# Hybrid decoder layer on 8 cores: order of the input loads, place of the weights' high halves, opening of the down banks

## What was changed

The rows of x in memory and in SBUF are padded so that the gains take 16 floats instead of 8 and each part begins at a multiple of 64 bytes; the parameters are padded too. The second half of x is issued right after the first, the weight units 1 and 2 once the first half has landed, the parameters once the second half has. The split of unit 1 moves behind all 8 blocks of x on ScalarE and VectorE. High halves of keys are written one step earlier. In the two loops that renew rows, high halves of weights move from the row loop (and, before the feed-forward part, from the way to the root guess) to the loop of squares behind it; one stays, at row 6. The queries' first group is one unit instead of two. The fill matmuls before the first up unit go from 20 to 23. The four down banks are opened each at its first product.

```diff
@@ -75,7 +75,10 @@
 C_LN, C_EXP = C_KEEP + 1, C_KEEP + 1 + 1
 C_IDENT = C_EXP + 1
 NCONST = C_IDENT + P
-X_HALF = KD + KD // 2 * W
+LINE = 16
+X_GAINS = -(-KD // LINE) * LINE
+X_HALF = X_GAINS + KD // 2 * W
+NPARC = -(-(NPAR + NCONST) // LINE) * LINE
 
 
 Z_POOL, Z_CONF, Z_GATE = 0, NP_, NP_ + NC_
@@ -84,7 +87,7 @@
           [c for j in range(NS_) for c in (Z_C + j, Z_X + j, Z_B + j)]
 Y_ORDER = [5, 6, 7, 0, 1, 2, 3, 4]
 VG = 2
-FILL = {("pt", 4): 4, ("up", 0, 0): 20}
+FILL = {("pt", 4): 4, ("up", 0, 0): 23}
 UP = [(j, e) for j in range(KF) for e in range(2)]
 NDOWN = KF
 DOWN_TAIL = 3
@@ -166,11 +169,11 @@
 
         raw = sb("raw", [P, RAWS, BLOCK])
         pair = sb("pair", [P, PAIRS, 2, BLOCK], F32R)
-        x_gained = sb("x_gained", [P, KD + KD * W])
-        x_gain, xs = x_gained[:, 0:KD], x_gained[:, KD:KD + KD * W].rearrange("p (k t) -> p k t", k=KD)
+        x_gained = sb("x_gained", [P, X_GAINS + KD * W])
+        x_gain, xs = x_gained[:, 0:KD], x_gained[:, X_GAINS:X_GAINS + KD * W].rearrange("p (k t) -> p k t", k=KD)
         hs = sb("hs", [P, 2, KD, W], F32R)
         ys = sb("ys", [P, KD, TE])
-        par_const = sb("par_const", [P, NPAR + NCONST])
+        par_const = sb("par_const", [P, NPARC])
         parv, constv = par_const[:, 0:NPAR], par_const[:, NPAR:NPAR + NCONST]
         ones = sb("ones", [P, P])
         small = sb("small", [P, 40])
@@ -375,10 +378,13 @@
 
             load(0)
             sp.dma_start(x_gained[:, 0:X_HALF], x[:, 0:X_HALF]).then_inc(x_in[0], 16)
+            sp.dma_start(x_gained[:, X_HALF:X_GAINS + KD * W], x[:, X_HALF:X_GAINS + KD * W]).then_inc(x_in[1], 16)
+            sp.wait_ge(x_in[0], 16)
             load(1)
-            sp.dma_start(x_gained[:, X_HALF:KD + KD * W], x[:, X_HALF:KD + KD * W]).then_inc(x_in[1], 16)
+            load(2)
+            sp.wait_ge(x_in[1], 16)
             sp.dma_start(par_const[:, :], par).then_inc(par_in, 16)
-            for u in range(2, 5):
+            for u in range(3, 5):
                 load(u)
             sp.dma_start(mem_raw, mem).then_inc(mem_in, 16)
             sp.dma_start(maps_raw[:, :], maps).then_inc(maps_in, 16)
@@ -464,8 +470,7 @@
                 if k % (KD // 2) == 0:
                     sc.wait_ge(x_in[k // (KD // 2)], 16)
                 hi("x", hs[:, 0, k, :], xs[:, k, :], x_gain[:, k:k + 1])
-                if k == KD // 2 - 1:
-                    weights_hi(1)
+            weights_hi(1)
             for k in range(KD):
                 if 3 <= k < KD - 1:
                     sc.wait_ge(x_added, k - 2)
@@ -534,8 +539,8 @@
 
             for c in range(KD + VG):
                 following(*(("k", c) if c < KD else ("v", 0, c - KD)))
-                if c >= 3:
-                    key_hi(c - 3)
+                if c >= 2:
+                    key_hi(c - 2)
                 if c in (0, 2):
                     sconv_hi(1 + c // 2)
 
@@ -549,7 +554,6 @@
                     done(sc, ("v", half, b))
                     hi("v", v_s[:, 0, b, half * D // 2:(half + 1) * D // 2], bank(("v", half, b))[:, :], mem_col[:, b:b + 1])
 
-            key_hi(KD - 1)
             for i in range(NP_):
                 map_hi(i)
             for g in range(VG, 2 * VG):
@@ -605,8 +609,10 @@
             results("out", TE, "mix_post_norm", next_unit([("out", c) for c in range(2, KD)] + [("v", 1, 0)]))
             following("v", 1, 1)
             root_guess("sum_mix", D, TE)
-            ahead = {0: ("v", 1, 2), 3: ("v", 1, 3), 5: ("q", 0), 7: ("q", 1)}
-            rows_hi("out", "att", "xattn_pre_norm", lambda c: following(*ahead[c]) if c in ahead else None)
+            ahead = {6: ("v", 1, 2)}
+            after_rows = {0: ("v", 1, 3), 4: ("q", 0), 7: ("q", 1)}
+            rows_hi("out", "att", "xattn_pre_norm", lambda c: following(*ahead[c]) if c in ahead else None,
+                    lambda c: following(*after_rows[c]) if c in after_rows else None)
 
 
             def query_hi(c):
@@ -660,9 +666,10 @@
                 if n == PAIR_PT + PAIR_PV - 2:
                     following("o", 1)
 
-            results("o", TE, "xattn_post_norm", next_unit([("o", c) for c in range(2, KD)] + [("up", *UP[0]), ("up", *UP[1])]))
+            results("o", TE, "xattn_post_norm", next_unit([("o", c) for c in range(2, KD)] + [("up", *UP[0])]))
             root_guess("sum_o", D, TE)
-            rows_hi("o", "ffn", "ffn_pre_norm", between=lambda c: following("up", *UP[2]) if c == 5 else None)
+            after_rows = {1: ("up", *UP[1]), 6: ("up", *UP[2])}
+            rows_hi("o", "ffn", "ffn_pre_norm", between=lambda c: following(*after_rows[c]) if c in after_rows else None)
 
 
             def newest_taps(j):
@@ -810,8 +817,7 @@
             ve.wait_ge(x_in[0], 16)
             for k in range(KD):
                 lo("x", k, hs[:, 1, k, :], xs[:, k, :], hs[:, 0, k, :], x_gain[:, k:k + 1])
-                if k == KD // 2 - 1:
-                    second_half(1)
+            second_half(1)
             for k in range(1, KD - 1):
                 ve.wait_ge(x_squared, k + 1)
                 if k > 1:
@@ -1334,8 +1340,8 @@
                                    m == 0, m == M // P - 1)
                 ins.then_inc(job_done, 1)
 
-            project("q", [(c,) for c in range(2)], halves(hs), lo_ready["att"], TE)
-            for c in range(2, KD - 1):
+            project("q", [(0,)], halves(hs), lo_ready["att"], TE)
+            for c in range(1, KD - 1):
                 if c == SUM_ATT_AT:
                     dst = open_bank("sum_att")
                     pe.wait_ge(h_added["att"], KD - 1)
@@ -1372,24 +1378,24 @@
                 if n == SUM_AT:
                     column_sums("sum_ffn", [(total[:, :], h_added["ffn"], KD - 1)], TE)
                 project("up", [UP[n]], halves(hs), None, TE)
-            def down(k, b, banks):
+            def down(k, b):
                 unit = split_ready("down", k)
                 pe.wait_ge(lo_ready["gated"], k + 1)
                 for h in range(DB):
-                    ins = products(banks[DB * b + h][:, :], cut(halves(gated), every, k, slice(b * P, (b + 1) * P)),
+                    dst = open_bank(("down", b, h)) if k == 0 else bank(("down", b, h))
+                    ins = products(dst[:, :], cut(halves(gated), every, k, slice(b * P, (b + 1) * P)),
                                    block_of(unit, h, DW), k == 0, k == KF - 1)
                     if k == KF - 1:
                         ins.then_inc(job_done, 1)
                 if k < KF - 1 and b == TB - 1:
                     ins.then_inc(unit_used, 1)
 
-            banks = [open_bank(("down", b, h)) for b, h in TOKEN_MAJOR]
             for k in range(KF - DOWN_TAIL):
                 for b in range(TB):
-                    down(k, b, banks)
+                    down(k, b)
             for b in range(TB):
                 for k in range(KF - DOWN_TAIL, KF):
-                    down(k, b, banks)
+                    down(k, b)
 
 
 
...
```

More of the change, by code:

```diff
@@ L1439 @@
         rows = feature_major(padded[core * T:core * T + W]).reshape(P, KD * W)
-        in_maps.append({"x": np.ascontiguousarray(np.concatenate([gains, rows], 1)),
-                        "par": np.ascontiguousarray(np.concatenate([par, const], 1)), **shared})
+        in_maps.append({"x": np.ascontiguousarray(np.concatenate([gains, np.zeros((P, X_GAINS - KD), np.float32), rows], 1)),
+                        "par": np.ascontiguousarray(np.concatenate([par, const, np.zeros((P, NPARC - NPAR - NCONST), np.float32)], 1)),
+                        **shared})
     nc = bacc.Bacc("TRN2", target_bir_lowering=False, num_devices=CORES)
```

## What the kernel has to compute

```python
def rms_norm(x, g):
    return x * lax.rsqrt(jnp.mean(x * x, axis=-1, keepdims=True) + EPS) * g

def reference(x, mem, ...):            # D_MODEL 1024, SEQ 2048, N_MEM 256, 4 heads, D_FF 2816
    mem_n = rms_norm(mem, mem_norm)
    h = rms_norm(x, mix_pre_norm)
    z = h @ w_in                       # 1024 -> 2176
    zp, za, zg, zb, zc, zx = jnp.split(z, split_at, axis=-1)
    ya = pool_mixer(zp, maps, scale)   # windows 2, 4, 8, 16
    yb = conformer_conv(za, zg, ...)   # 31 taps, layer norm, silu
    yc = short_gated_conv(zb, zc, zx, sconv_w)
    x = x + rms_norm(jnp.concatenate([ya, yb, yc], -1) @ w_out, mix_post_norm)
    h = rms_norm(x, xattn_pre_norm)
    x = x + rms_norm(cross_attention(h, mem_n, wq, wk, wv, wo), xattn_post_norm)
    h = rms_norm(x, ffn_pre_norm)
    u = causal_dwconv(h @ w_up, w_conv)          # 3 taps
    gate, val = jnp.split(u, 2, axis=-1)
    return x + rms_norm((silu(gate) * val) @ w_down, ffn_post_norm)
```

## Where the time went without the edit

| what | value |
|---|---|
| time, median of 3 runs | 426.88 us (425.43 to 427.66) |
| profiled execution, its own time | 427.24 us |
| its span on the slowest core | 424.1 us |
| TensorE matmuls busy | 397.2 us (94%) |
| ScalarE / VectorE / GpSimd busy | 247.2 / 223.2 / 303.1 us |
| waits of TensorE for the low half of rows (L798) | 14.7 us in 5, the longest 9.6 us |
| waits for other low halves (L796) / for VectorE's reads of up banks (L1120) | 3.7 us in 4 / 1.2 us in 2 |
| one high half of a unit (L436, ScalarE) / one low half (L403, GpSimd) | 1060 ns / 2393 ns |
| issue of x to its landing, first half / second half | 7.1 / 10.2 us |

### One profiled run, no edit

One profiled execution on the slowest core, in us unless ns is written; L12 is line 12 of the kernel. 1 busy time (PEld: TensorE's weight loads), 2 busy tenths in 40 slices (PEclk: granted clock), 3 DMA queues, 4 the chain that ended last, 5 costly groups with the idle time before them and its releaser, 6 DMA issues.

```text
span 424.1 us, 7443 instructions; the slowest of 8 cores (422.0 to 424.1 us)
## 1 busy us (share of the span) xinstructions
PE 397.2 (94%) x2842; PEld 374.0 (88%) x2842; DVE 223.2 (53%) x552; ACT 247.2 (58%) x433; POOL 303.1 (71%) x144
## 2 busy tenths in 40 slices
PE   0999989999999969999999999999999999999993
PEld 1899989997999869989999999999999998888882
DVE  2549999976522993673129655445555547000006
ACT  4699446444895366573755786656666655533423
POOL 2569999996469548422790798888888884998830
PEclk9999999999999989999999999999999999999998
DMA  8996556776337453611384476666676663786002
GB/s 209 326 309 170 176 151 180 208 223 173 113 113 225 156 150 104 195 51 51 98 201 151 103 208 194 191 185 177 185 195 168 187 192 104 196 209 192 0 0 100
DMA packets 19187, 69.14 MB, mean 163 GB/s; under 512 B 2128, under 2 KB 2384, under 8 KB 19024
## 3 DMA queue, kind: packets, MB, share of 16 engines
q1 hardware_dynamic: 19152, 68.67, 56.5%
HBM read 67.61 MB, written 1.05 MB: 162 GB/s over the span
## 4 chain that ended last, share of the span: by engine, by line
PE 71%; DVE 17%; ACT 6%; issue 3%; DMA 2%; SPq 0%; DVEq 0%; ACTq 0%
PE bank L1205 23%; PE bank L1206 23%; PE bank L1207 23%; DVE bank L845 5%; ACT pair L436 2%; DMA x_gained<-x 2%; DVE hs L798 2%; DVE x_gained L1022 1%; PE bank L1238 1%; PE bank L1324 1%; DVE bank L933 1%; DVE ys L1014 1%; DVE bank L889 1%; DVE split L796 1%; DVE work L886 1%
## 5 line engine op out<-in xcount | busy, mean ns | idle before, releaser
L403 POOL TENSOR_TENSOR pair<-raw,pair 128x1024 fp32r<-128x1024 f32 (+1 forms) x123 | 292.2, 2393 | 102.4 <-ACT pair L436 102.2
L436 ACT ACTIVATE pair<-raw 128x1024 fp32r<-128x1024 f32 x123 | 129.9, 1060 | 101.8 <-PE bank L1207 99.0
L1205 PE MATMUL bank<-hs,pair 128*128 128x258 f32 (+3 forms) x552 | 161.0, 292 | 16.8 <-DVE hs L798 14.7
L1206 PE MATMUL bank<-hs,pair 128*128 128x258 f32 (+3 forms) x552 | 158.8, 288 | 0.0
L1207 PE MATMUL bank<-hs,pair 128*128 128x258 f32 (+3 forms) x552 | 158.2, 287 | 0.0
L1205 PEld LDWEIGHTS bank<-hs,pair 128*128 128x128 f32 x552 | 106.4, 193 | 19.4 <-issue 11.2
L1206 PEld LDWEIGHTS bank<-hs,pair 128*128 128x128 f32 x552 | 106.5, 193 | 0.1
L1207 PEld LDWEIGHTS bank<-hs,pair 128*128 128x128 f32 x552 | 106.5, 193 | 0.0
L1205 PE MATMUL bank<-split,pair 128*128 128x258 f32 (+1 forms) x192 | 54.5, 284 | 1.6 <-DVE split L796 1.6
L1207 PE MATMUL bank<-split,pair 128*128 128x258 f32 (+1 forms) x192 | 54.2, 282 | 0.0
L1206 PE MATMUL bank<-split,pair 128*128 128x258 f32 (+1 forms) x192 | 54.1, 282 | 0.0
(11 more groups left out here) (129 smaller groups left out, 414.5 us busy)
## 6 DMA issues: line engine op xcount, KB each, us to landing
raw<-w_up SPq DMA_DIRECT2D x44, 512.0 KB, 4.1
raw<-w_down SPq DMA_DIRECT2D x22, 512.0 KB, 4.0
raw<-w_in SPq DMA_DIRECT2D x17, 512.0 KB, 8.8
raw<-wk SPq DMA_DIRECT2D x8, 512.0 KB, 3.6
raw<-wv SPq DMA_DIRECT2D x8, 512.0 KB, 3.8
raw<-w_out SPq DMA_DIRECT2D x8, 512.0 KB, 4.5
raw<-wq SPq DMA_DIRECT2D x8, 512.0 KB, 4.4
raw<-wo SPq DMA_DIRECT2D x8, 512.0 KB, 3.6
```

The lines of the kernel that those rows point to most:

```text
L403: nc.gpsimd.tensor_tensor(pair[:, u % PAIRS, 1, 0:n], raw[:, u % RAWS, 0:n], pair[:, u % PAIRS, 0, 0:n].bitcast(F32), ALU.subtract).then_i ...
L436: nc.scalar.activation(pair[:, u % PAIRS, 0, :], raw[:, u % RAWS, :], ACT.Copy).then_inc(hi_done, 1)
L1205: nc.tensor.matmul(dst, sh, mh, start=first, stop=False)
L1206: nc.tensor.matmul(dst, sh, ml, start=False, stop=False)
```

## Expected

TensorE ends last, busy 94% of the span, so only its idle time and slow clock can be won. Terms 0.7 + 3.7 + 0.5 + 0.8 + 0.2 = 5.9 us take 426.9 to 421.0 us, range 418.3 to 424.3.

## Timing with the edit

Change in run time: -1.2%.

The changed kernel takes 422.04 us (median of 10 runs), the kernel before 427.09 us in the same comparison: a ratio of 0.9876, interval 0.9859 to 0.9893, or 5.3 us less. The profiled execution took 421.33 us, with a span of 419.5 us on the slowest core. Every ratio leaves out the runs in which cores of a die show a lower granted clock and the time is 1 to 8% longer, whatever the kernel: one of the ten of the changed kernel (457.14 us, which is why the two medians differ by 5.1 us and the ratio says 5.3), none of the kernel before in that comparison, and three of four where the high halves were moved alone, which so has no ratio.

A forecast was written before the change was run, and what follows sets the result against it.

The forecast's parts named there:

- This term: Row loop for queries: two waits of 3.37 us shrink to about 1.3 us, slow clock returns 1.7 us; 3.7 us together.
- The start: First unit: with the second half of x ahead of the next weights, the 0.89 us wait goes, counted as 0.7 us.
- the strongest way to the other side: Weights come late or later splits miss their units: new waits of some 4 us, clock falls, 429 us; slower 0.03.
- Keys: Key projection: the earlier key halves give 0.2 us at most, as VectorE was busy up to the awaited low half.
- Feed-forward rows: Ahead of up: one high half of 1.06 us leaves the way to the root guess, freeing about 0.5 of 0.85 us.
- Fills: Ahead of the up projection: three more fill matmuls hide in the rest of the 0.85 us wait.
- Down: Ahead of down: the first products need only the bank freed longest ago, so 0.8 us of waiting goes.

## Review

### Why the total was right, and where its steps missed

The forecast was 5.9 us less, from 426.9 to 421.0 us, and 5.3 us less was measured (422.04 us, inside the range of 418.3 to 424.3 us). The gain comes from the rows for the queries, which no longer wait for VectorE while it is held beside GpSimd's splits of weights: that part alone took 5.0 us off. The forecast had named this cause, with too small a size, and other steps missed in both directions, so that the near hit of the total is in part luck.

**The main cause, shown.** In the loop that renews the rows for the queries, VectorE's operations that read only SBUF were held as long as a GpSimd split of weights (the subtraction that makes the low half of a unit) ran beside them. Before the change two low halves took 4.88 us beside two splits of together 4.96 us, against 0.48 us for one elsewhere; two more operations took 2.35 and 2.54 us beside single splits of 2.43 and 2.40 us. The loop, from the first renewed row to the last low half, took 16.6 us. The last row came at 155.3 us, TensorE waited 1.85 and 1.52 us and then ran for a while at 1.2 GHz (granted clock 0.86 over the 12 us from 150 us). After the change one operation was held, for 2.33 us, and the loop took 10.7 us. With the high halves moved behind the loop and one query unit in the first group, and nothing else of the change, the kernel took 422.3 us, ratio 0.9883, 5.0 us less; the stretch from the column sum of the mixer's result to that of the rows for the queries shrank from 35.23 to 30.73 us on core 3, and the granted clock at the end of the loop was 1.00. With the single first unit alone, the high halves left in the loop, it took 430.51 us, 2.9 us more, since TensorE had less to do while the held rows were awaited. With the high halves moved alone the stretch shrank by just 0.67 us on core 3 and 1.15 us on the mean of four, as the first group then waited 3.12 us for the split of its second unit. Neither part is the gain; the two together are. The high halves that were moved are ScalarE's work, and ScalarE also writes the high halves of the rows, so a slow ScalarE would be a rival; but before the change VectorE waited for it once in the loop, for 0.19 us.

The Trainium skill, page "SBUF — State Buffer", section "Who interferes with whom", says that VectorE and GpSimd share one port pair by an exclusive lock, and that a VectorE instruction with two SBUF inputs contends with a GpSimd instruction that reads SBUF. The traces agree: low halves with two SBUF tensors took 2.33 to 2.6 us beside a split instead of 0.48, while operations with an input in a PSUM bank (L769 to L790 of the kernel before, 0.42 us each) ran at their usual length beside the two splits from 134.2 to 139.0 us:

```profile
136.61 0.42 DVE L779 TENSOR_TENSOR work<-work,bank 128x258 f32<-128x258 f32 x1
...
134.20 4.77 POOL L403 TENSOR_TENSOR pair<-raw,pair 128x1024 fp32r<-128x1024 f32 x2
```

**This term was sized too small.** 3.7 us were forecast: 3.37 us of waits cut to 1.3 us, and 1.7 us for the slow clock. Measured were 4.63 us in the whole change on core 3, and 4.99 us on the mean of all eight. The waits fell further than forecast, to 0.65 us: the last row's low half was held by one split, as forecast, but TensorE still had matmuls of the mem values and of seven rows to run for most of that time. The clock was priced too high. Before the change, in steps of 2 us:

```profile
154.00:156.00 2.00, 0.64 (x3) 0.64 (x4) 1.90 (x3) 0.33 (x1) 1.02 (x1) 0.70 0.57 229
156.00:158.00 2.00, 2.00 (x11) 2.00 (x11) 1.58 (x5) 1.45 (x5) 0.00 (x0) 0.50 0.91 193
158.00:160.00 2.00, 2.00 (x18) 2.00 (x18) 1.82 (x4) 2.00 (x4) 0.00 (x0) 0.95 0.20 78
```

A part of the lower clock falls before 155.36 us, while TensorE waited anyway, and costs nothing. From there 12 matmuls took 2.75 us up to 158.11 us, 1.3 us more than at the full clock. The rest, 3.3 us, is the waits with the slower start of the matmuls around them.

The same skill, page "TensorE: Matmul & The Clock Gate", section "What's actually happening", says that the default state is throttled and activity releases the throttle. The trace agrees: between the two waits matmuls of 258 columns still followed at 0.12 us, after the second they followed at 0.21 us until 158.11 us and, with TensorE working without a gap, at 0.12 us from there; after the single wait of 0.65 us they kept 0.12 us.

**The start missed in sign.** The step said that with the second half of x ahead of the next weights the wait of 0.89 us goes, worth 0.7 us. That wait did go, but the weights were held until the first half of x had landed, and the forecast had that price only as the strongest way to the other side, not in its sum. SyncE issued the weights at 9.61 us:

```profile
9.61 0.80 SPq L377 DMA_DIRECT2D raw<-w_in  x2
```

The rate of the DMA engines of core 3 after the change, from 8 to 14 us in 40 slices of 0.15 us, shows what it cost:

```profile
GB/s 154 154 216 247 216 308 431 369 307 215 246 184 154 123 31 61 31 0 0 0 0 109 82 109 82 55 0 218 246 382 328 355 437 410 382 410 382 382 382 382
```

From 10.1 to 12.05 us little moves, 43 GB/s on the mean. Everything behind lands later, and ScalarE finds the sixth unit missing:

```profile
27.39 1.06 ACT L442 ACTIVATE pair<-raw 128x1024 fp32r<-128x1024 f32 x1 [2.26 <-DMA raw<-w_in]
```

So TensorE waited 1.23 and 1.68 us for splits, and the stretch from the column sum of x to that of mem grew by 2.2 us on core 3 and by 1.7 us on the mean of eight. The new order of the loads, with the later split of unit 1, alone made the kernel before 1.8 us slower (429.42 us, ratio 1.0042); the whole change with the old start and 20 fills took 419.7 us, 2.1 us less than with the new one. That the new start costs this is shown by doing and by undoing it. It was run as a whole only: that the held loads are what costs, and not the order of the halves of x or the later split of the second unit, is read from the DMA rate and from ScalarE's wait for data.

**Keys.** At most 0.2 us was forecast, from a wait of 1.32 us in the keys that VectorE itself set. That wait stayed (1.44 us). Another, ahead of the first value products, fell from 1.05 to 0.34 us, and the stretch from the column sum of mem to that of the mixer's result shrank by 0.7 us in both kernels that have the earlier key halves (the changed one and its variant with the old start), and in none of the six without them. Both also have the padding. The program moves the last key's high half from behind the loop into it, and the wait that fell is one for VectorE's low half, the operation that follows such a high half. The key part was not run alone, so this is read from traces.

**Feed-forward rows: gained and given back.** 0.5 us was forecast for taking one high half away from the root guess (the logarithm and exponential from which the root of a norm starts), 0.34 us came. Then 0.64 us was lost behind it. The splits that moved into the squares now run beside VectorE's two-column scaling, which reads SBUF alone, in the chain that frees the up banks. VectorE and GpSimd after:

```profile
236.03 0.79 DVE L1117 TENSOR_SCALAR work<-work,par_const 128x2 f32<-128x2 f32 x1
...
232.04 4.75 POOL L409 TENSOR_TENSOR pair<-raw,pair 128x1024 fp32r<-128x1024 f32 x2 [0.78 <-ACT pair L442]
```

and before:

```profile
239.30 0.23 DVE L1111 TENSOR_SCALAR work<-work,par_const 128x2 f32<-128x2 f32 x1
...
234.26 4.75 POOL L403 TENSOR_TENSOR pair<-raw,pair 128x1024 fp32r<-128x1024 f32 x2 [11.16 <-ACT pair L436]
```

Before, the scaling started at 239.30 us, after the splits' end at 239.01, and took 0.23 us. After, it started at 236.03 and ended at 236.82, just as the splits did (236.79). Its 0.56 us more are the growth of TensorE's wait from 0.38 to 0.93 us. The forecast looked for this effect in one loop and not in the place to which the splits went. The variant with the old start has the same picture 2.2 us earlier: the scaling takes 0.79 us and ends at 234.62 us, the splits end at 234.59. That the splits held it is read from these ends, not tried.

**Fills.** That three more fill matmuls ahead of the first up unit would hide was right, but not their size: 40 matmul records for the 20 of before took 4.63 us, 0.23 us for each fill, so three are 0.7 us, where the forecast had left 0.35 us for them. They ended at 221.4 us, past the first rows, and still cost nothing, because the rows' pace set the end of the stretch.

**Down.** 0.8 us forecast; with the banks opened one by one alone the stretch ahead of down shrank by 0.99 us and the kernel by 1.2 us (426.22 us, ratio 0.9971).

**What stays open.** Within down, matmuls of 512 columns followed each other at 232.4 ns in the changed kernel and in its variant with the old start, and at 234.3 ns in the kernel before: 0.6 us over the stage. No part that was run alone brings it (61.60 us or more against 61.12). It isn't made in that stage either: the matmuls of 512 columns for the mem values have the same two distances, 232.3 and 234.3 ns, before 135 us already, and those of 258 columns in the up projection follow at 120.3 ns in these two kernels and at 120.0 ns in all others. Three parts of the change were never run alone: the earlier key halves, the changed places of the high halves before the feed-forward rows, and the padding. Of these only the padding, which moves the buffers in SBUF, is there in every stage; that it is the cause is a guess.

In sum, by the means over the eight cores: the start was wrong by 2.4 us (0.7 us less forecast, 1.7 us more measured) and the feed-forward rows by 0.8 us (0.5 us less forecast, 0.3 us more measured). This was hidden by 1.3 us more than forecast in the queries, 0.5 us in the keys and 0.9 us in down and the stretch ahead of it. A total near the forecast is no proof of its terms.

### What to carry to other kernels

Look for VectorE operations that take as long as the GpSimd operation beside them: they are not slow, they are held. Moving the GpSimd work out of the critical loop cut it from 16.6 to 10.7 us here, with no operation of its own removed; then check what the moved work lies beside at its new place. When a loop is freed by delaying other inputs, cut the first consumer down to what is ready: here the two parts together took 5.0 us off, the first alone about 1 us (0.67 us of the stretch on one core, 1.15 us on the mean of four), and the second alone added 2.9 us. Don't hold a transfer back for one in front of it by waiting for its landing: the DMA engines were nearly idle for 2 us here. Whether the order of the issues alone would have won the wait was not run.

### What was not expected of the hardware

The granted clock made short waits dearer than they look: with four waits of together 5.3 us the granted clock of 12 us was 0.59, with two of together 3.37 us it was 0.86, with one of 3.12 us 0.86 too, and with one of 0.65 or 0.76 us it stayed at 1.00. And an operation on 2 columns, 0.23 us long, took 0.79 us beside a split: being short doesn't save it from being held.
